# Stick-breaking scores kept in SBUF and added to the suffix sums by VectorE, with new orders at the start, in the first expert tiles and at the end

### Which function is being tuned?

```python
def stick_breaking_attention(q, k, v):            # 8 heads of 64
    z = jnp.einsum('bhqd,bhkd->bhqk', q_blk, k) * scale
    causal = key_pos[None, :] < qpos[:, None]
    log_beta = jax.nn.log_sigmoid(z)
    log_one_minus = jnp.where(causal, jax.nn.log_sigmoid(-z), 0.0)
    rest = lax.cumsum(log_one_minus, axis=-1, reverse=True) - log_one_minus
    a = jnp.where(causal, jnp.exp(log_beta + rest), 0.0)
    return jnp.einsum('bhqk,bhkd->bhqd', a, v)
...
def chunk(xb):                                    # 128 tokens, 8 heads, top 16
    q = (xb @ w_query).reshape(B, C, PEER_HEADS, 2, PEER_HALF)
    s = jnp.einsum('bchpd,hpnd->bchpn', q, sub_keys)
    top_s, top_i = lax.top_k(s, PEER_TOPK)
    ...
    u = jnp.take(u_tab, ids, axis=0)
    v = jnp.take(v_tab, ids, axis=0)
    h = jnp.einsum('bcd,bced->bce', xb, u)
    a = jax.nn.gelu(h, approximate=False) * g
    return jnp.einsum('bce,bced->bcd', a, v)
```

### What does the change do?

The z of a block is copied by ScalarE from PSUM to the buffer of the weights (`sb_aT`). VectorE computes -|z| from that copy, once per head over all 1280 columns, and forms the softplus with a maximum. The suffix sums are computed alone in the score bank, VectorE adds them to the copy, block by block, and ScalarE takes the exponential in place. At the start the first weight block is loaded and split in halves, x is split by ScalarE and VectorE together, the first three weight blocks no longer pass through GpSimd, and the drains of the projections stand in other places among the rotary angles and the constants. In the first expert tiles the query products, the key scores and the choice for the next head are placed later or spread otherwise. In the last tile the weights follow their own group of rows at once, and those of the last group row by row. The diff is cut to its core.

```diff
-FIRST_QUERIES = {5: 1, 6: 1, 7: 1, 8: 2, 9: 1, 10: 2, 11: 1, 12: 2, 13: 1, 14: 2, 15: 2}
+LATER_BEGUN = {12: (0, 1), 13: (2, 3), 14: (4, 5), 15: (6, 7)}
...
+            load_half(0)
+            load_x(0)
+            load_x(1)
+            load_half(1)
+            for k in range(2, KD):
+                load_x(k)
+            load_block(1, 1, w_mix_d[0, 1])
+            load_block(2, 2, w_mix_d[0, 2])
...
-            load_block(1, 1, w_mix_d[0, 1])
+            sp.wait_ge(first_split, 2)
+            load_block(WRING, 0, w_mix_d[0, WRING])
             sp.dma_start(masks[:, :, :], masks_d).then_inc(const_loaded, 16)
-            load_block(2, 2, w_mix_d[0, 2])
...
-            for s in range(SEGS):
-                if s >= WRING:
-
-                    pool.wait_ge(unit_done, UNITS.index(s - WRING) + 1)
+            pool.sem_inc(w_split, WRING)
+            for s in range(WRING, SEGS):
+
+                pool.wait_ge(unit_done, UNITS.index(s - WRING) + 1)
                 split_block(s, s % WRING, s // WRING + 1)
...
-                pe.wait_ge(w_split, i * SEGS + seg + 1)
+                if isinstance(i, int) and i == 0 and seg < WRING:
+                    pe.wait_ge(first_split, (1, 3, 4)[seg])
+                else:
+                    pe.wait_ge(w_split, i * SEGS + seg + 1)
...
-            def head_scores(out, a, kb, stop):
-
-                r = slice(a * HD, (a + 1) * HD)
-                pe.matmul(out[:, 0:WIDTH[kb]], sb_kT[r, kb * P:(kb + 1) * P], sb_qT[r, kb * P:T],
-                          start=True, stop=False)
-                return pe.matmul(out[:, 0:P], masks[:, 0, :], masks[:, 1, :], start=False, stop=stop)
...
-                pe.wait_ge(abs_ready, i * 2 * NT + n + 1)
-                head_scores(SOFT[n % 2], a, kb, True).then_inc(z_ready, 1)
+                pe.wait_ge(z_copied, i * 2 * NT + n + 1)
+                out, r = SOFT[n % 2], slice(a * HD, (a + 1) * HD)
+                pe.matmul(out[:, 0:WIDTH[kb]], sb_kT[r, kb * P:(kb + 1) * P], sb_qT[r, kb * P:T],
+                          start=True, stop=False)
+                pe.matmul(out[:, 0:P], masks[:, 0, :], masks[:, 1, :], start=False, stop=True).then_inc(z_ready, 1)
...
                 pe.wait_ge(softplus_ready, i * 2 + a + 1)
-                pe.wait_ge(score_used, i * SCORES + n + 1)
+                if n < 2:
+                    pe.wait_ge(score_used, i * EXPS + 2)
+                else:
+                    pe.wait_ge(sum_added, i * 2 * NT + n - 1)
                 out = SCORE[n % 2]
-                head_scores(out, a, kb, False)
                 for block in range(kb, NT):
                     for j, part_ in enumerate((softplus_hi, softplus_lo)):
                         mm = pe.matmul(out[:, (block - kb) * P:WIDTH[kb]], neg_tri if block == kb else neg_ones,
                                        part_[a][:, OFF[block]:OFF[block] + WIDTH[block]],
-                                       start=False, stop=(block == NT - 1 and j == 1))
+                                       start=(block == kb and j == 0), stop=(block == NT - 1 and j == 1))
                 mm.then_inc(score_ready, 1)
...
-                pe.wait_ge(score_used, i * SCORES + 2 * NT + 2)
+                pe.wait_ge(weights_ready, i * 2 * NT + 2 * NT)
...
             def df_scores(i, t, m):
                 n = 2 * NT + 3 * t + m
-                pe.wait_ge(score_used, i * SCORES + n + 1)
+                softmax_bank_free(i, 3 * t + m)
...
                                 tile_queries(2)
+                            if e == 8:
...
-                            if e == 11:
+                            if e == 13:
                                 tile_scores(3)
-                        if ahead and first and t == 1 and e in FIRST_QUERIES:
-                            query_matmuls(h + 1, sum(FIRST_QUERIES.get(i, 0) for i in range(e)), FIRST_QUERIES[e])
+                        if first and 0 <= (t - 1) * TOPK + e - 5 < 2 * KD:
+                            query_matmuls(h + 1, (t - 1) * TOPK + e - 5, 1)
                         if ahead and not first and t < 2 and e % 2 == 0:
                             query_matmuls(h + 1, t * KD + e // 2, 1)
-                        if ahead and t == 2 and e in (2, 4):
-                            key_scores(h + 1, (e - 2) // 2)
+                        if ahead and t == 2 and e in ((7, 9) if first else (2, 4)):
+                            key_scores(h + 1, int(e in (4, 9)))
...
+            for k in range(KD):
+                act.wait_ge(xT_loaded[k], 16)
+                act.activation(xT_hi[:, k, :], xT_raw[:, k, :], ACT.Copy).then_inc(xT_rounded, 1)
+            for j in range(1, WRING):
+                act.wait_ge(w_loaded[j], 16)
+                act.activation(w_hi[:, j, :], w_raw[:, j, :], ACT.Copy).then_inc(w12_rounded, 1)
...
-                act.activation(softplus[a][:, OFF[kb]:OFF[kb] + WIDTH[kb]], SOFT[n % 2][:, 0:WIDTH[kb]],
-                               ACT.Relu).then_inc(relu_ready, 1)
+                act.activation(sb_aT[a][:, OFF[kb]:OFF[kb] + WIDTH[kb]], SOFT[n % 2][:, 0:WIDTH[kb]],
+                               ACT.Copy).then_inc(z_copied, 1)
...
-                act.wait_ge(abs_ready, i * 2 * NT + (a + 1) * NT + 2)
+                act.wait_ge(abs_ready, i * 2 + a + 1)
...
-                act.wait_ge(score_ready, i * SCORES + n + 1)
-                act.activation(sb_aT[a][:, OFF[kb]:OFF[kb] + WIDTH[kb]], SCORE[n % 2][:, 0:WIDTH[kb]],
-                               ACT.Exp).then_inc(score_used, 1)
+                act.wait_ge(sum_added, i * 2 * NT + n + 1)
+                c = slice(OFF[kb], OFF[kb] + WIDTH[kb])
+                act.activation(sb_aT[a][:, c], sb_aT[a][:, c], ACT.Exp).then_inc(weights_ready, 1)
...
+                        if not ahead and (t, g) == (NT - 1, TOPK // GROUP - 1):
+                            act.wait_ge(row_used, (h * NT + t + 1) * TOPK)
+                            for e in range(TOPK - GROUP, TOPK):
+                                gelu_row(h, t, e)
+                            continue
...
-                        if ahead and (t, g) == ((1, 5) if first else (1, 0)):
+                        if ahead and (t, g) == ((1, 7) if first else (1, 0)):
                             copy_queries(h + 1, 0)
-                        if ahead and (t, g) == (2, 0):
+                        if ahead and (t, g) == ((2, 3) if first else (2, 0)):
                             copy_queries(h + 1, 1)
-                        if ahead and (t, g) == (2, 3):
+                        if ahead and (t, g) == ((2, 4) if first else (2, 3)):
...
-            for k in range(KD):
-                dve.wait_ge(xT_loaded[k], 16)
-                dve.tensor_copy(xT_hi[:, k, :], xT_raw[:, k, :]).then_inc(xT_rounded, 1)
+            def split_half(j):
+                c = slice(j * D // 2, (j + 1) * D // 2)
+                dve.wait_ge(w0_loaded[j], 16)
+                dve.tensor_copy(w_hi[:, 0, c], w_raw[:, 0, c]).then_inc(w0_rounded, 1)
+                dve.wait_ge(w0_rounded, j + 1)
+                dve.tensor_tensor(w_lo[:, 0, c], w_raw[:, 0, c], w_hi[:, 0, c].bitcast(F32),
+                                  ALU.subtract).then_inc(first_split, 1)
+
...
+            def rest_of_block(j):
+                dve.wait_ge(w12_rounded, j)
+                dve.tensor_tensor(w_lo[:, j, :], w_raw[:, j, :], w_hi[:, j, :].bitcast(F32),
+                                  ALU.subtract).then_inc(first_split, 1)
+
+            split_half(0)
+            rest_of_x(0)
+            rest_of_x(1)
+            split_half(1)
+            for k in range(2, KD):
+                rest_of_x(k)
+            rest_of_block(1)
+            unit(0, 0)
+            rest_of_block(2)
...
-            for j in range(2):
-                k, r = (rope_cos, rope_r) if j == 0 else (rope_cos, rope_k)
+
+            def whole_turns(j):
+
...
+
+            def rest_of_turn(j):
...
-                unit(0, j)
+
+            whole_turns(0)
+            unit(0, 1)
+            rest_of_turn(0)
+            unit(0, 2)
...
-            def take_abs(i, a, kb):
+            whole_turns(1)
+            unit(0, 3)
+
+            def take_abs(i, a):
+
+                dve.wait_ge(z_copied, i * 2 * NT + (a + 1) * NT + 2)
+                dve.scalar_tensor_tensor(soft_log[a], sb_aT[a], -1.0, sb_aT[a], ALU.mult, ALU.min).then_inc(abs_ready, 1)
+
+            def add_z(i, a, kb):
 
                 n = a * NT + kb
-                w = WIDTH[kb]
-                dve.wait_ge(relu_ready, i * 2 * NT + n + 1)
-                positive = softplus[a][:, OFF[kb]:OFF[kb] + w]
-                dve.scalar_tensor_tensor(soft_log[a][:, OFF[kb]:OFF[kb] + w], positive, -2.0, SOFT[n % 2][:, 0:w],
-                                         ALU.mult, ALU.add).then_inc(abs_ready, 1)
+                dve.wait_ge(score_ready, i * SCORES + n + 1)
+                c = slice(OFF[kb], OFF[kb] + WIDTH[kb])
```

(131 more changed lines are left out.)

28 lines of the change are left out of this document (11 added, 17 removed).

### What does the profiler show before the change?

How to read it: one execution, slowest core, us unless ns; L and a number is a source line. 1 busy time by engine, 2 the same in 40 slices (tenths; PEclk the granted TensorE clock), 3 DMA queues, 4 the chain that set the end, 5 groups by cost and what they waited for, 6 DMA issues and landing times.

```text
span 1977.7 us, 18118 instructions
## 1 busy us (share of the span) xinstructions
PE 1714.2 (87%) x5312; PEld 926.5 (47%) x5312; DVE 1250.5 (63%) x3057; ACT 484.2 (24%) x1236; POOL 874.9 (44%) x724
## 2 busy tenths in 40 slices
PE   6999999999999789798788889789879878887776
PEld 4667676678888444333333333333333323332332
DVE  8344535443335777776676777677677677777766
ACT  1332324121111323222222222222222222222221
POOL 5333333757785545343444433343344344344441
PEclk8999999999999989999999899999999999999998
DMA  5111111133333999999999999999999999999995
GB/s 194 67 43 53 53 53 53 48 102 111 117 111 107 414 363 424 422 423 423 423 423 423 423 423 423 423 424 423 422 417 423 423 418 423 413 421 422 401 412 215
DMA packets 94109, 603.06 MB, mean 305 GB/s; under 512 B 10704, under 2 KB 11984, under 8 KB 27088
## 3 DMA queue, kind: packets, MB, share of 16 engines
q0 software_dynamic: 73728, 536.90, 65.4%
q1 hardware_dynamic: 20304, 65.27, 9.4%
HBM read 600.04 MB, written 2.10 MB: 304 GB/s over the span
## 4 chain that ended last, share of the span: by engine, by line
PE 42%; DMA 42%; DVE 7%; issue 5%; ACT 2%; POOL 1%; SPq 0%; POOLq 0%; DVEq 0%; ACTq 0%
DMA region_a<-in_uv,ids 29%; PE bank L1023 11%; PE bank L636 7%; PE bank L637 7%; PE bank L638 7%; DMA rows_x<-in_uv,ids 6%; DMA rows_m<-in_uv,ids 6%; PE bank L682 2%; DVE region_a L1714 2%; PE bank L994 2%; PE bank L706 1%; ACT region_b L1216 1%; POOL region_a L554 1%; PE bank L725 1%; PE bank L716 1%
## 5 line engine op out<-in xcount | busy, mean ns | idle before, releaser
L1023 PE MATMUL bank<-region_a,region_b 128*128 128x512 f32 x1360 | 658.5, 625 | 142.4 <-ACT region_b L1216 142.3
L554 POOL DMA_INDIRECT region_a<-in_uv,ids x340 | 354.9, 1044 | 518.7 <-PE bank L1023 449.4
L1714 DVE CUSTOM_DVE_ANT_0 region_a<-region_a,oT 128x1024 f32<-128x1024 f32 x340 | 416.0, 1225 | 229.0 <-DMA region_a<-in_uv,ids 228.4
L1023 PEld LDWEIGHTS bank<-region_a,region_b 128*128 128x128 f32 x1360 | 257.4, 197 | 518.4 <-issue 269.5
L1216 ACT ACTIVATE region_b<-const,act_w 128x128 f32<-128x128 f32 x512 | 177.5, 394 | 847.0 <-DVE act_w L1651 846.9
L1023 PE MATMUL bank<-rows_x,region_b 128*128 128x512 f32 x344 | 170.5, 631 | 45.5 <-ACT region_b L1216 45.3
L499 POOL TENSOR_SCALAR w_hi<-region_a 128x1024 fp32r<-128x1024 f32 x66 | 71.2, 1078 | 269.9 <-PE bank L638 233.6
L1023 PE MATMUL bank<-rows_m,region_b 128*128 128x512 f32 x344 | 164.9, 614 | 27.3 <-ACT region_b L1216 27.0
L636 PE MATMUL bank<-xT_hi,w_hi 128*128 128x512 f32 x416 | 172.6, 415 | 17.3 <-DVE xT_lo L1299 9.4
L637 PE MATMUL bank<-xT_lo,w_hi 128*128 128x512 f32 x416 | 166.3, 400 | 0.0
L638 PE MATMUL bank<-xT_hi,w_lo 128*128 128x512 f32 x416 | 166.2, 399 | 0.0
(11 more groups left out here) (234 smaller groups left out, 2117.0 us busy)
## 6 DMA issues: line engine op xcount, KB each, us to landing
region_a<-in_w_mix SPq DMA_DIRECT2D x36, 512.0 KB, 3.2
region_a<-in_w_gate SPq DMA_DIRECT2D x24, 512.0 KB, 5.7
region_b<-in_w_query SPq DMA_DIRECT2D x8, 1024.0 KB, 9.0
region_a<-in_w_out SPq DMA_DIRECT2D x15, 512.0 KB, 3.5
region_b<-in_w_br SPq DMA_DIRECT2D x24, 256.0 KB, 2.7
region_a<-in_uv,ids POOLq DMA_INDIRECT x340, 18.1
region_b<-in_xT SPq DMA_DIRECT2D x8, 256.0 KB, 5.7
region_a<-in_x SPq DMA_DIRECT2D x2, 1024.0 KB, 7.1
```

The source lines that it names most:

```text
L554: pool.indirect_dma_start(row_slot(n), None, uv_d, bass.IndirectOffsetOnAxis(ap=ids[:, t, e:e + 1], axis=0)).then_inc(row_loaded[n % RING] ...
L1023: mm = pe.matmul(VSUM[t % 2][c][:, :], diag[:, n % RING, :], row_slot(n)[:, D + c * 512:D + (c + 1) * 512], start=(e == 0), stop=(e == TOP ...
L1714: ins = dve.tensor_tensor_reduce(row_slot(n)[:, 0:D], row_slot(n)[:, 0:D], x1[:, t, :], 1.0, 0.0, ALU.mult, ALU.add, hid[:, t, e:e + 1])
```

### What were the times without the change?

| what | value |
|---|---|
| time, median of 3 runs (lowest to highest) | 1982.25 us (1979.5 to 1982.62) |
| profiled execution: its time, its span | 1979.57 us, 1977.7 us |
| PE, DVE, ACT, POOL busy over the span | 87%, 63%, 24%, 44% |
| 100 to 300 us: PE busy, DVE busy | 97.16 + 97.49 us, 47.80 + 46.84 us of 200 |
| 20 to 40 us: PE busy, granted clock | 13.43 us of 20, 0.75 |
| 430 to 620 us: PE busy | 189.45 us of 190 |
| data moved at 620 to 640 us, 640 to 660 us | 4 GB/s, 406 GB/s |
| data moved at 680 to 740 us, three stretches of 20 us | 368, 353, 380 GB/s |
| data moved at 760 to 1000 us | 423 GB/s |

### What was expected?

TensorE was taken to set the pace to about 640 us, then DMA at about 423 GB/s. Savings of 28.8 + 11 + 3 + 1 - 1.6 = 42 us gave 1940 us, range 1929 to 1954.

### Faster or slower?

Run time went down by 0.95%.

The changed kernel takes 1963.76 us (median of 4 runs, 1962.8 to 1964.4) against 1982.43 us of the kernel before in the same session: a ratio of 0.9905, 95% interval 0.989 to 0.9919. That is 18.7 us faster where 42 were forecast. The profiled execution took 1964.4 us and its span is 1962.4 us, 15.3 us shorter than the span before.

What follows compares the result with a forecast made beforehand.

Steps and rivals of the forecast that it cites:

- all 28.8 us of removed TensorE work: Stick-breaking rounds: dropping the second score computation frees TensorE of 32 blocks averaging 0.90 us, all coming off the time: 28.8 us.
- It has room: VectorE in the rounds: under half busy, so eight additions per round replacing eight smaller subtractions were to fit.
- strongest way to the other side: VectorE's in-order queue stalls TensorE about 10 us a round, new choice places delay gathers: 1992 us; slower: chance 0.04.
- The start: Projections before the first scores: run almost back to back, first scores near 35 instead of 46.11, saving 11 us.
- the memory tokens' split: At the start: the condition that could hold back the 11 us gain; no size of its own.
- The last block's addition and exponential: Before each round's value product: the last weights take an addition, then an exponential, costing some 0.4 us a round, 1.6 total.
- The end: Behind the last weights: TensorE still had 14 matmuls, 6.29 us; weighing row by row saves about 3 us.
- The gather stage: Expert gathers, DMA-paced at about 423 GB/s: TensorE time saved before the first gather moves the whole stage forward one for one.
- the new places of queries and choices: Second and third tile: later query places may give 1 or 2 us where DMA dips; new choice places might delay gathers.

### Why was the prediction wrong, and what held?

**The main cause.** The change made the kernel 18.7 us faster (1982.43 to 1963.76 us), not 42, because the TensorE time that it saved in the rounds turned into waiting for VectorE. The product of weights and values, which ends the stick part of each round, starts at 91.88 and for the fourth time at 364.40 us before, and at 78.68 and 350.44 us after: 272.5 and 271.8 us for three rounds, though 21.6 us of TensorE's products had been taken out of them. In the second and third round TensorE stands for 5.4 us before the memory key projection, until VectorE has drained the memory queries, and then runs its next products at a granted clock of 0.56. The drain sits in VectorE's queue behind the second head's softplus, whose two last operations take 1.55 and 3.50 us in place of 0.83 and 1.49 because GpSimd splits weights at the same time. With two of those splits a round merely held until that softplus is done, the kernel took 1951.42 us, 12.3 us less, and TensorE's wait fell to 2.0 us. With the removed products put back as bare TensorE work, 28.8 us of them, the kernel lost only 7.5 us (1971.28).

**The step that failed: all 28.8 us of removed TensorE work come off the time, since TensorE is busy 97 per cent of it.** The amount of work was right: 7.2 us a round, read off the chain of waits. What it was worth was not: with the whole score path of before put back, and all else left changed, the kernel took 1972.12 us, so the path brought 8.4 us, some 5 us either way. The busy share told who set the pace with that work in place. It said nothing of how far behind the next engine was. Before, in the second round, VectorE waited 0.90 us for TensorE at the drain, and the drain was done 1.60 us before TensorE needed it (167.57 and 169.17 us). So 2.50 us of room stood against the 3.6 us of products that were removed ahead of that need, and 1.1 us of waiting would be left with nothing else changed. That room was in the timeline of the kernel before and was the number to ask for.

**"It has room", said of VectorE since it was busy under half, missed too.** Its load did fit: it is busy 65% of the span and not full. Its order did not. The prediction had set eight additions a round against eight subtractions, and these are alike (0.69 us each at 128x512); but two whole -|z| of 1.49 us each come on top, which it left out. From the first to the second value product VectorE is busy 41.6 us before, 47.5 after, and 44.1 with the splits held. In the second round the second head's softplus started 16.2 us behind that head's first score product before (145.90 to 162.10 us), 17.7 us in the changed kernel (132.77 to 150.46) and 17.0 with the splits held (133.39 to 150.42). These 0.8 us and the missing room of 1.1 make 1.9 of the 2.0 us of wait that the held splits left; the rest of the 5.4 came by the collision. The prediction had named the right danger, VectorE's in-order queue of additions and drains, as its strongest way to the other side, at 10 us a round; it came to about 7 in two of the four rounds (5.4 of wait and 2 of slow clock) and less in the others, and it ate the gain without turning it into a loss. What it had not thought of was GpSimd. Its split of the next weights is released by TensorE's last use of the old ones. As TensorE came earlier in the round and VectorE later, the split moved from just behind the softplus to beside it. The rounds show it without any experiment: the low part of the softplus takes 1.49, 3.50, 3.50 and 2.23 us in them, and TensorE waits 0.6, 5.4, 5.5 and 2.2.

The Trainium skill, in "SBUF — State Buffer", section "Who interferes with whom", states that "A DVE instruction with two SBUF inputs contends with a GpSimd instruction that reads SBUF", and that the later one is blocked until the earlier is through. This trace agrees: the low part was issued at 153.56 us, GpSimd's subtraction ended at 152.93 + 2.79 = 155.72 us, and 155.72 + 1.49 is 157.21, where the row ends at 157.06.

**The start, forecast at 11 us, was mis-sized.** The first scores came at 31.45 us and not 46.04, earlier even than the 35 forecast. But the third block waited 2.4 us for ScalarE's copy, which stood behind the split of the memory tokens, and the fourth projection's drain stood behind the second angle until 39.30 us; from 35 to 45 us TensorE ran at a granted clock of 0.61 and 0.70 (two stretches of 5 us). With the old score path and the new start the first round's value product came at 86.66 us against 91.88, so the start is worth 5.2 us there and 3.6 us at the first gather. That is for the old score path, whose -|z| made TensorE wait 6.19 us at 40.23 us in this start; what the start is worth with the new path, whose two waits for ScalarE's copies and one for that drain are 4.8 us, no run separates. The prediction had named the memory tokens' split as what could hold it, and then gave it no microseconds.

**What held.** The last block's addition and exponential cost 0.35 us a round (0.37 to 0.72 us of wait before the value product), forecast at 0.4. The end gave 2.3 us of the 3 forecast: 17.4 us from the last landing to the end of the span became 15.1, since the closing sums begin 3.7 us behind the last row's diagonal (1949.43 to 1953.14 us) and not 6.4 (1962.05 to 1968.47). The gather stage passes on nearly all of what comes before it: 1322.2 us before, 1321.6 after, from the first issue to the last landing, and 1319.1 to 1324.9 in the six other kernels. The 0.6 us between before and after are far inside this spread, so the 1 to 2 us forecast for the new places of queries and choices are not shown. By one trace of each kernel the parts add up: 8.8 us for the score path and 3.6 for the start (both at the first gather), 0.6 and 2.3 make 15.3, the difference of the two spans; the medians differ by 18.7.

**What stays open.** With the splits held and VectorE's -|z| earlier as well, the bare products cost 20.6 of their 28.8 us. The traces place the missing 8: the products delay the first round's value product by 2.6 us where 7.2 went in, and the three rounds behind it by 18.7 of 21.6; and behind the last value product the kernel without them loses 2.9 us to the one with them (276.7 and 273.8 us to the first gather). That last stretch takes 273.1 to 276.7 us in the seven kernels with the new start. TensorE's waits there for VectorE's part of the differential head go with it: 7.2 us in all where it takes 276.7, 6.2 at 275.3 (the changed kernel), 3.6 at 273.4 (splits held). The long ones lie where VectorE's operations stand beside GpSimd's splits, as in the rounds. So the changed kernel most likely loses some 2 us there too (275.3 against 273.4), but no run moves those splits.

### What carries over to other kernels?

When work is taken from an engine that is busy 97% of the time, look up, at each result that it needs from another engine, how long that engine had waited for it and how long before the need the result was ready: that slack (here 0.90 and 1.60 us at the decisive drain), and not the removed time (3.6 us ahead of it), bounds what is gained up to that point. Then ask what starts earlier because the engine is faster, and what that will run into. A split on GpSimd that is released by TensorE moves with it, and plain waits that keep it off VectorE's critical operations were worth 12.3 us here.

### What was not expected of the hardware?

- VectorE's 128x1280 subtraction of two SBUF operands takes 1.49 us alone and 3.50 us beside GpSimd's subtraction; its cast 0.83 and 1.55 us. It goes the other way too: GpSimd's 128x1024 subtraction takes 2.38 us alone, and 3.49 us where it began at 337.16 us, during VectorE's low part (336.18 to 338.41 us) of the fourth round.
- A wait of 5.43 us was followed by products at the lower clock level (granted clock 0.50, 1.2 GHz): 0.41 us each where the same take 0.28, for 4.6 us until 162.5. The wait of 0.6 us in the first round had no such tail, and behind the 2.2 us of the fourth round six products took the usual 0.28 or so, the seventh 0.36 and the next ones 0.41. The Trainium skill, in "TensorE: Matmul & The Clock Gate", section "What's actually happening", puts the throttled level as the default, which activity releases; the rows agree in that the clock was down behind the long wait and came back to 1.00 while TensorE worked.
